# High casts behind the expert loop move to ScalarE by quarters, the row norm takes two passes, and first tiles are normed and turned ahead

### Which function is being tuned?

```python
def first_block(x, ...):        # norm, two attentions, then 32 experts (top 4 per token)
...
def swiglu(x, w13, w2):
    g, u = jnp.split(x @ w13, 2, axis=-1)
    return (jax.nn.silu(g) * u) @ w2

def layer_norm(x, g, b):
    xf = x.astype(F32)
    mu = jnp.mean(xf, -1, keepdims=True)
    var = jnp.mean(jnp.square(xf - mu), -1, keepdims=True)
    return ((xf - mu) * lax.rsqrt(var + LN_EPS) * g.astype(F32) + b.astype(F32)).astype(x.dtype)

def second_block(x, ...):       # 256 tokens x 1024, behind the experts
    h = x
    for i in range(DEPTH_2):    # i = 0: gated_deltanet, i = 1: moba_attention
...
        h = layer_norm(DEEPNORM_ALPHA * h + mix, ln1_g[i], ln1_b[i])
        h = layer_norm(DEEPNORM_ALPHA * h + swiglu(h, f_w13[i], f_w2[i]), ln2_g[i], ln2_b[i])
    return h
```

### What does the change do?

- ScalarE makes the high part of every weight load from the first feed-forward on, a quarter at a time (a half where the load has 6 blocks), and the high part of the turned tiles; VectorE subtracts to get the low part. TensorE waits for each quarter and for each half of a turned tile.
- The row norm takes two passes: (x - mean) times gain, then times the inverse deviation plus bias.
- The turn of the second gated tile stands inside a product of the first; the first tile's norm and turn stand behind it inside the second tile's last product. The first chunk of a feed-forward does gate and up for tile 0, then for tile 1. The second half of the output columns of a feed-forward finishes tile 0 before tile 1's last two pieces. The norm of tile 0 is queued ahead of the adds of tile 1.

The diff, cut to its core:

```diff
         return G_MOBA_OUT + 3 + (load - LOAD_MOBA_OUT), None
     layer = 0 if load < LOAD_MOBA else 1
     i = load - LOAD_FFN[layer]
+    if i == 0:
+        return G_FFN[layer] + 3, None
     if i < 12:
         return G_FFN[layer] + 2 * i + 2, None
...
+def parts_of(load):
+
+    return 4 if LOAD_SHAPES[load][0] % 4 == 0 else 2
+
+
+def parts_done(load, part):
+
+    return sum(parts_of(i) for i in range(LOAD_GDN_OUT, load)) + part + 1
+
+
+def gate_product(layer, j, tile):
+
+    return G_FFN[layer] + 4 * j + (2 * tile if j == 0 else tile)
+
+
+def up_product(layer, j, tile):
+
+    return G_FFN[layer] + 4 * j + (2 * tile + 1 if j == 0 else 2 + tile)
...
-            if tile == 0 and c:
-                events.append(("split", LOAD_MOBA + c + 1, 1))
+            events.append(("split", LOAD_MOBA + c + 1, 2 * tile))
             events.append(("half", c, tile, 1))
-            if tile and c < 5:
-                events.append(("split", LOAD_MOBA + c + 2, 0))
             if c >= 3 and step < 10:
                 events.append(("attend", step))
                 step += 1
+            events.append(("split", LOAD_MOBA + c + 1, 2 * tile + 1))
     while step < MOBA_UNITS + 2:
-        if step == 14:
-            events.append(("split", LOAD_MOBA_OUT + 1, 0))
         events.append(("attend", step))
+        if 11 <= step < 15:
+            events.append(("split", LOAD_MOBA_OUT + 1, step - 11))
...
+                part_, inside = divmod(k, kn // parts_of(load))
+                if inside == 0:
+                    pe.wait_ge(split_ready, parts_done(load, part_))
+
+            def turned_wait(first, tile, k):
+
+                if k % 4 == 0:
+                    pe.wait_ge(turn_done, first + 2 * tile + k // 4 + 1)
+
+            def second(g, lhs, load, kn, n, turned_at=None, between=None):
 
                 bank = g % GB
                 pe.wait_ge(gemm_free[bank], g // GB)
                 for k in range(kn):
+                    if between and k == between[0]:
+                        between[1]()
+                    if turned_at:
+                        turned_wait(*turned_at, k)
...
-            for tile in range(NT):
+            def turn_gated(tile):
+
                 pe.wait_ge(o_gated, tile + 1)
                 turn(4, tile, o_gated_rows)
-                pe.wait_ge(turn_done, TURN_GDN + 2 * tile + 2)
-                for n in range(2):
-                    second(G_GDN_OUT + 2 * tile + n, tok(tile), LOAD_GDN_OUT + n, KD, 512)
+
+            def turn_normed(i):
+
+                pe.wait_ge(ln_done, i + 1)
+                turn(5, i % 2, res)
+
+            def mixer_out(g, load, first, layer, between):
+
+                for tile in range(NT):
+                    for n in range(2):
+                        at = None
+                        if (tile, n) == (0, 1) and between:
+                            at = (KD // 2, between)
+                        if (tile, n) == (1, 1):
+                            at = (2, lambda: turn_normed(4 * layer))
+                        second(g + 2 * tile + n, tok(tile), load + n, KD, 512, (first, tile), at)
+
+            turn_gated(0)
+            mixer_out(G_GDN_OUT, LOAD_GDN_OUT, TURN_GDN, 0, lambda: turn_gated(1))
...
-                for j, n in enumerate(FFN_CHUNKS):
+                for tile in range(NT):
+                    for part_ in range(2):
+                        second(g + 2 * tile + part_, tok(tile), LOAD_FFN[layer] + part_, KD, 512,
+                               (TURN_LN1[layer], tile),
+                               (2, lambda: turn_normed(4 * layer + 1))
+                               if (tile, part_) == (0, 1) else None)
+                g += 4
+                for j, n in list(enumerate(FFN_CHUNKS))[1:]:
                     for part_ in range(2):
                         for tile in range(NT):
-                            if (j, part_) == (0, 0):
-                                pe.wait_ge(ln_done, 4 * layer + tile + 1)
-                                turn(5, tile, res)
-                                pe.wait_ge(turn_done, TURN_LN1[layer] + 2 * tile + 2)
                             second(g, tok(tile), LOAD_FFN[layer] + 2 * j + part_, KD, n)
                             g += 1
-                            if j and part_ == 0:
+                            if part_ == 0:
                                 turn_hidden(2 * j - 2 + tile)
...
+                def w2_piece(n, piece, tile):
+
+                    k0, k1 = W2_PARTS[piece]
+                    load = LOAD_FFN[layer] + 12 + 3 * n + piece
+                    i = g + 2 * n + tile
+                    if piece == 0:
+                        pe.wait_ge(gemm_free[i % GB], i // GB)
+                    s_ = slice(tile * P, (tile + 1) * P)
+                    kn = k1 - k0
+                    for k in range(kn):
+                        split_wait(load, k, kn)
+                        mm = exact(ps[:, i % GB, :],
+                                   (hid_high[:, k0 + k, s_], hid_low[:, k0 + k, s_]),
+                                   [part_place(load, a, kn, 512)[:, k, :] for a in range(2)],
+                                   start=(k0 + k == 0), stop=(k0 + k == 21))
+                    if piece == 2:
+                        mm.then_inc(gemm_ready, 1)
+                    elif tile:
+                        mm.then_inc(w2_used, 1)
+
+                for piece in range(3):
+                    if piece == 2:
+                        turn_hidden(10)
+                        turn_hidden(11)
+                    pe.wait_ge(hid_split, 12 * layer + 4 * (piece + 1))
+                    for tile in range(NT):
+                        w2_piece(0, piece, tile)
+                for tile in range(NT):
+                    w2_piece(1, 0, tile)
+                for tile in range(NT):
+                    w2_piece(1, 1, tile)
+                    if layer == 0 and tile:
+                        pe.wait_ge(ln_done, 3)
+                        turn(6, 0, res)
+                    w2_piece(1, 2, tile)
...
-                        if c == 0:
-                            pe.wait_ge(ln_done, 2 + tile + 1)
+                        if c == 0 and tile:
+                            pe.wait_ge(ln_done, 4)
                             turn(6, tile, res)
-                            pe.wait_ge(turn_done, TURN_MOBA_IN + 2 * tile + 2)
                         pe.wait_ge(gemm_free[g % GB], g // GB)
                     for k in range(4 * half, 4 * half + 4):
+                        if c == 0:
+                            turned_wait(TURN_MOBA_IN, tile, k)
...
             pe.wait_ge(mb_o, MOBA_UNITS)
             turn(7, 0, o_m)
             turn(7, 1, o_m)
-            for tile in range(NT):
-                pe.wait_ge(turn_done, TURN_MOBA_OUT + 2 * tile + 2)
-                for n in range(2):
-                    second(G_MOBA_OUT + 2 * tile + n, tok(tile), LOAD_MOBA_OUT + n, KD, 512)
+            mixer_out(G_MOBA_OUT, LOAD_MOBA_OUT, TURN_MOBA_OUT, 1, None)
             feed_forward(1)
...
                 k, n = LOAD_SHAPES[load]
                 if q == 0:
                     act.wait_ge(loaded2[load % len(RAW_SLOTS)], 16 * (load // len(RAW_SLOTS) + 1))
-                s_ = slice(k // 4 * q, k // 4 * q + k // 4)
+                    if load >= LOAD_GDN_OUT + 2:
+                        used_up(act, load - 2)
+                w = k // parts_of(load)
+                s_ = slice(w * q, w * q + w)
                 act.activation(part_place(load, 0, k, n)[:, s_, :], raw_place(load, k, n)[:, s_, :],
                                ACT.Copy).then_inc(pre_cast, 1)
+
+            def cast_load(load):
+
+                for q in range(parts_of(load)):
+                    cast_part(load, q)
+
+            def turn_high(first, tile):
+
+                for b in range(2):
+                    act.wait_ge(turned, first + 2 * tile + b + 1)
+                    act.activation(act_high[:, 4 * b:4 * b + 4, tile * P:(tile + 1) * P],
+                                   ps[:, 4 + 2 * tile + b, :].rearrange("p (k n) -> p k n", n=P),
+                                   ACT.Copy).then_inc(act_high_done, 1)
...
-                        read_out(act, g - 2)
+                        read_out(act, up_product(layer, j - 1, tile))
                     act.activation(silu_g[:, tile, 0:n], ps[:, g % GB, 0:n], ACT.Silu)\
                         .then_inc(gemm_free[g % GB], 1)
                     if j:
                         hidden_out(layer, i - 2)
+                    if tile:
+                        cast_load(LOAD_FFN[layer] + 2 * j + 2)
+                        cast_load(LOAD_FFN[layer] + 2 * j + 3)
+                cast_load(LOAD_FFN[layer] + 14)
...
+            def mixer_norm(layer):
+
+                first = LOAD_FFN[layer]
+                ln_squares(4 * layer)
+                cast_part(first, 0)
+                turn_high(TURN_LN1[layer], 0)
+                for q in range(1, 4):
+                    cast_part(first, q)
```

(196 more changed lines are left out.)

47 lines of the change are left out of this document (10 added, 37 removed).

### Where does the old version spend its time?

One profiled execution on the slowest core, in us unless ns is written; L12 is line 12 of the kernel. 1 busy time (PEld: TensorE's weight loads), 2 busy tenths in 40 slices (PEclk: granted clock), 3 DMA queues, 4 the chain that ended last, 5 costly groups with the idle time before them and its releaser, 6 DMA issues.

```text
span 2129.2 us, 25008 instructions
## 1 busy us (share of the span) xinstructions
PE 2012.5 (95%) x10104; PEld 1284.4 (60%) x10104; DVE 1052.4 (49%) x1645; ACT 369.9 (17%) x602; POOL 82.8 (4%) x107
## 2 busy tenths in 40 slices
PE   7989999999999999999999999999889997979997
PEld 5767776444444344443444437879768875767885
DVE  5654474333323333322333234667576766667765
ACT  3444351111011011010110112233101001210100
POOL 1210000000000000000000000105100000000000
PEclk9999998999999999999999999999989998999998
DMA  6433246999999999999999993322135453324561
GB/s 236 158 124 108 91 159 261 413 428 428 428 428 428 427 428 427 428 428 428 427 427 428 427 428 127 133 105 80 60 139 178 162 195 138 120 81 176 177 207 50
DMA packets 106448, 560.16 MB, mean 263 GB/s; under 512 B 5905, under 2 KB 11281, under 8 KB 81809
## 3 DMA queue, kind: packets, MB, share of 16 engines
q1 hardware_dynamic: 102528, 551.61, 64.7%
q10 hardware_dynamic: 3856, 7.67, 1.1%
HBM read 558.21 MB, written 1.05 MB: 263 GB/s over the span
## 4 chain that ended last, share of the span: by engine, by line
PE 59%; DMA 23%; DVE 10%; issue 3%; ACT 2%; POOL 2%; SPq 0%; ACTq 0%; POOLq 0%; DVEq 0%
DMA ring<-in_w_gate_up_dram 23%; PE ps L1008 12%; PE ps L743 9%; PE ps L744 8%; PE ps L745 8%; PE ps L1034 4%; PE ps L983 3%; PE ps L1089 2%; DVE split_w L1766 2%; PE ps L971 1%; PE ps L1097 1%; PE ps L803 1%; POOL small L691 1%; PE ps L1183 1%; PE ps L1169 1%
## 5 line engine op out<-in xcount | busy, mean ns | idle before, releaser
L1008 PE MATMUL ps<-ring,arena 128*64 128x512 f32 x2048 | 451.4, 595 | 10.2 <-DMA ring<-in_w_gate_up_dram 10.2
L1008 PEld LDWEIGHTS ps<-ring,arena 128*64 128x64 f32 x2048 | 142.6, 137 | 302.8 <-issue 275.5
L2142 DVE TENSOR_SCALAR arena<-ps 128x512 f32<-128x512 f32 x32 | 22.1, 692 | 506.7 <-PE ps L1008 506.7
L743 PE MATMUL ps<-split_w,act_parts 128*128 128x512 f32 (+1 forms) x544 | 218.5, 402 | 28.4 <-DVE act_parts L1725 28.4
L1034 PE MATMUL ps<-ring,arena 128*64 128x512 f32 x1024 | 226.8, 595 | 0.0
L744 PE MATMUL ps<-split_w,act_parts 128*128 128x512 f32 (+1 forms) x544 | 213.5, 392 | 0.0
L745 PE MATMUL ps<-split_w,act_parts 128*128 128x512 f32 (+1 forms) x544 | 212.6, 391 | 0.0
L1725 DVE TENSOR_TENSOR split_w<-ring,split_w 128x2048 fp32r<-128x2048 f32 (+2 forms) x88 | 188.9, 2147 | 3.0
L1034 PEld LDWEIGHTS ps<-ring,arena 128*64 128x64 f32 x1024 | 70.7, 137 | 133.3 <-issue 133.3
L983 PEld LDWEIGHTS ps<-arena 128*128 128x128 f32 x1056 | 129.9, 200 | 27.5 <-issue 27.5
L743 PEld LDWEIGHTS ps<-split_w,act_parts 128*128 128x128 f32 x544 | 107.5, 198 | 50.5 <-DVE act_parts L1725 30.9
(11 more groups left out here) (321 smaller groups left out, 2512.7 us busy)
## 6 DMA issues: line engine op xcount, KB each, us to landing
ring<-in_w_gate_up_dram SPq DMA_DIRECT2D x128, 2048.0 KB, 21.9
ring<-in_w_down_dram SPq DMA_DIRECT2D x64, 2048.0 KB, 19.8
ring<-in_f_w_dram SPq DMA_DIRECT2D x28, 2048.0 KB, 7.9
ring<-in_w_in_dram SPq DMA_DIRECT2D x14, 2048.0 KB, 7.9
ring<-in_a_w_in_dram SPq DMA_DIRECT2D x8, 2048.0 KB, 8.0
ring<-in_b_w_qkv_dram SPq DMA_DIRECT2D x6, 2048.0 KB, 8.0
ring<-in_f_w_dram SPq DMA_DIRECT2D x4, 1536.0 KB, 6.9
ring<-in_w_out_dram SPq DMA_DIRECT2D x2, 2048.0 KB, 10.4
```

Of the source, the lines that this page charges most:

```text
L743: pe.matmul(dst, lh, rh, start=start, stop=False)
L1008: mm = pe.matmul(ps[half, bank, :], xeT[:, 2 * c + j, :], w[:, j, at:at + 512], start=False, stop=(c == 3 and j == 1), skip_group_check=True)
L2142: dve.tensor_scalar(gate_c, ps[:, 1, :], 7.0, None, ALU.min).then_inc(m_gate, 1)
```

### How long did it take before?

| what | before |
| --- | --- |
| time, median of 3 runs | 2126.29 us |
| the profiled execution's own time | 2131.22 us |
| its span | 2129.2 us |
| TensorE busy over the span | 2012.5 us (95%) |
| VectorE | 1052.4 us (49%) |
| ScalarE | 369.9 us (17%) |
| GpSimd | 82.8 us (4%) |

### Faster or slower?

New time over old: 0.9725, so faster.

The changed kernel took 2069.9 us (median of 4 runs, 2067.43 to 2072.0), the kernel before in the same comparison 2128.89 us: a ratio of 0.9725, 95% interval 0.9713 to 0.9737. It is 59.0 us faster; 2083 us had been predicted, and the lower end of the range was 2071 us. In the runs further down, one execution with the casts back on VectorE (2885.91 us) and one with the output pieces in the old order (5143.43 us) were slow ones, and the medians leave them out; two later expectations still reckon with 9.9 and 3.6 us for these two kernels, figures that have them in.

A forecast was written before the change was run, and what follows sets the result against it. TensorE was taken to set the pace behind the expert loop, idling at stage passages. Savings of 26 us (passages), 8 us (end) and 9 us (clock) made 43 us: predicted 2083 us, range 2071 to 2101.

The forecast's parts named there:

- TensorE sets the pace, and the gain lies at the passages: Behind the expert loop: TensorE is busy all through a feed-forward and idle 40 us together in the three passages between stages.
- The forecast rival: At the 44 loads: ScalarE's in-order casts hold up its evictions, 1.05 us each, 46 us, about 2129 us; slower 0.03.
- About 14 of the 40 us of idle time stay: Three passages: tile 1's norm still ends some 3 us after tile 0's products, so about 14 us of idle remain.
- the term of 26 us saved: Three passages: of 40 us of TensorE idle time about 14 are kept, 26 us saved.
- Half of the clock comes back, 9 us: Passages: clocks of 0.85, 0.80 and 0.85 withhold about 19 us while TensorE works; fewer pauses return half, 9 us.
- Nothing changes inside the attention: Inside the feed-forward and the attention: no saving expected.
- The end saves 8 us: End of the kernel: only one tile's norm, in two passes, stays behind the last product; about 8 of 16 us saved.

### Why was the prediction wrong in size, and right in its direction?

The main cause of the 59.0 us is that TensorE no longer stands still where one stage passes to the next: twice from an output product over a norm to a feed-forward, and once from a feed-forward over a norm to the attention. In these three passages its idle time fell from 40.0 to 4.9 us, and the same matmuls, no longer run behind pauses, took 14.4 us less of busy time, at a mean granted clock of 0.97 to 0.98 where it had been 0.89. That is 49.5 us of the 61.6 us between the two traces. No single part of the change carries it. The chain from the last product of one stage to the first of the next was cut at several places in a row, and each cut has its own price. With one part undone alone the kernel took 2085.5 us (turns back behind the products they stood in: 15.6 us lost), 2078.5 us (high casts back on VectorE: 8.6 us), 2079.6 us (norm in three passes: 9.7 us) and 2073.4 us (output pieces in the old order: 3.5 us). With all four undone it took 2108.4 us, 38.5 us lost where the four singly make 37.4; with TensorE also waiting for half loads and whole turned tiles, 2120.1 us, 11.7 us more.

**TensorE sets the pace, and the gain lies at the passages: right.** The feed-forwards took 122.39 us before and 122.24 us after. The forecast rival, a ScalarE whose casts hold up the evictions there, did not come about in them: ScalarE went from 11.44 to 49.84 us busy in that stretch, and TensorE's idle time there stayed at 1.96 and 1.95 us. In the attention such casts did cost time, as told below.

**About 14 of the 40 us of idle time stay, since the second tile's norm ends some 3 us after the first tile's products: this step failed, and it is the largest miss.** 4.9 us stayed, so the term of 26 us saved measured 35.1. The 3 us was an estimate for which no row of the trace before was given. In the first passage of the changed kernel VectorE's timeline shows the two passes of the second tile's norm, the second one behind the inverse deviation:

```profile
1550.99 1.28 DVE L2502 SCALAR_TENSOR_TENSOR arena<-res,small,arena 128x1024 f32<-128x1024 f32 x1
1552.72 1.28 DVE L2506 SCALAR_TENSOR_TENSOR res<-arena,small 128x1024 f32<-128x1024 f32 x1 [0.45 <-POOL small L731]
```

The norm ends at 1554.0 us (1552.72 + 1.28). The chain of TensorE in that stretch has the first tile's turn at 1542.49 us and the second tile's at 1554.29 us, inside the first tile's second product, whose matmuls go on behind it:

```profile
1542.49 0.87 PE ps L800 x8
1554.29 0.87 PE ps L800 x8
1555.19 0.50 PE ps L766
```

The turn stands behind two of that product's eight blocks, so 18 of its 24 matmuls follow. VectorE finished the second tile's low parts at 1558.6 us (1557.33 + 1.28) and took up the finished product at 1559.70 us:

```profile
1557.33 1.28 DVE L1848 TENSOR_TENSOR act_parts<-ps,act_parts 128x512 fp32r<-128x512 f32 x2
1559.70 0.69 DVE L2553 TENSOR_TENSOR arena<-arena,ps 128x512 f32<-128x512 f32 x1 [1.09 <-PE ps L768]
```

So the norm ended some 5 us before the first tile's products did, not 3 us after, and TensorE went on without a wait. Of the 4.9 us that stayed, 2.9 lie ahead of the first output product, and 1.0 us, in the passage into the attention, is a wait of the second tile's turn for its norm. In the last passage 0.01 us of idle time is left.

Two parts of the change have no place in the forecast's term for the passages. The first tile now does both gate and up before the second tile is wanted, so the second tile's norm has two products above it. With the gate product alone above it, which ended at about 1552.9 us (1552.54 + 0.39 in TensorE's timeline), the parts at 1558.6 us would have come some 5.7 us late; this is an estimate from these times, as no run put that order back by itself. And only one pass stands behind the inverse deviation: with three passes put back, the three passages took 2.7, 4.5 and 2.2 us more.

**Half of the clock comes back, 9 us: the direction was right, the size short.** The busy time of the same matmuls fell by 14.4 us in the passages. (The forecast took about 19 us as withheld while TensorE worked; its rows give 20.) What a pause costs beyond itself is seen at the start of the first passage, where the change left two waits, 1.86 us ahead of TensorE's turns and 1.02 us behind them. The chain there has the turns, the second gap, and then matmuls 0.43 us apart, at a granted clock of 0.50:

```profile
1519.96 1.09 PE ps L800 x8
1521.05 1.02 issue
1522.07 0.76 PE ps L766
1522.84 0.43 PE ps L767
1523.26 0.43 PE ps L768
1523.69 0.43 PE ps L766
```

Where the matmuls follow the turns without a gap, as in the last passage, the timeline has them 0.23 us apart, at a granted clock of 1.00:

```profile
1846.80 0.40 PE L768 MATMUL ps<-split_w,act_parts 128*128 128x512 f32 x1
1847.04 0.39 PE L766 MATMUL ps<-split_w,act_parts 128*128 128x512 f32 x1
1847.26 0.39 PE L767 MATMUL ps<-split_w,act_parts 128*128 128x512 f32 x1
```

The two rates are those of 1.2 and 2.4 GHz. The Trainium skill, page "TensorE: Matmul & The Clock Gate", Part 1, puts it as "the default state is throttled, and activity releases the throttle"; this trace agrees, with the passages' clock at 0.89 while they held 9 to 17 us of pauses each and 0.97 to 0.98 once those were gone. The Trainium skill, in the section "Wait — 56ns, not 53.3ns?" of the page "TensorE: Matmul & The Clock Gate", gives 426.7 ns start to start for a matmul of 512 columns while cold and 215.7 ns once warm; the trace has 0.43 us and 0.23 us, so the slow one agrees and the fast one is a little longer here.

**Nothing changes inside the attention: wrong by 4.25 us.** It took 96.52 us before and 92.27 us after. TensorE's idle time in it stayed the same (11.23 and 11.18 us); its busy time fell from 85.29 to 81.09 us. Most of that belongs to the passage ahead of it: the kernel before enters the attention out of a pause of 3.16 us and the changed kernel without one, and the first 7 us, here of the kernel before and then of the changed kernel, ran at a granted clock of 0.58 and 1.00:

```profile
1787.80:1794.80 7.00, 7.00 (x21) 5.71 (x22) 0.26 (x2) 1.09 (x2) 0.00 (x0) 0.58 0.87 300
1750.73:1757.73 7.00, 7.00 (x36) 5.84 (x35) 4.08 (x7) 3.59 (x6) 0.00 (x0) 1.00 0.01 5
```

By these clocks the pause cost the kernel before about 2.9 of those 4.2 us (0.42 of 7.00 us), an estimate. The casts on ScalarE worked the other way: with them back on VectorE, and all else changed, the attention took 87.3 us, 5.1 us less than in the changed kernel. There ScalarE and VectorE work in turn on a short chain, and a cast of 1.05 us on one with a low part of 1.23 us behind it on the other stands in that chain. What made up for these 5.1 us is in part open: with all four parts undone and VectorE casting by quarters between the attention's steps it took 87.4 us, so those quarters are the likely help, but no run put the half loads back.

**The end saves 8 us: it saved 6.0.** From the last wait for a hidden tile to the end the traces have 53.72 and 47.71 us. TensorE's idle time there fell by 7.6 us (15.34 to 7.72), near the forecast, but its busy time rose by 1.6 us. Both kernels have the same two waits of 1.02 and 0.93 us for that tile; behind them the granted clock was 1.00 in the kernel before (2075.48 to 2080.00 us) and 0.58 in the changed kernel (2019.89 to 2024.00 us). Why the same pauses cost clock in one and not in the other, no run shows.

The sum by these terms: 43 us forecast; 9.1 more of idle time, 5.4 more of clock, 4.25 in the attention, 2.0 less at the end, and 1.5 us that the two traces already differ by ahead of the change's stretch, with 0.3 us in the feed-forwards. That gives 61.6 us, the difference of the two spans; the medians differ by 59.0 us. Some 9 us of the gain stay unassigned: the kernel with the four parts undone and the coarse waits, at 2120.1 us, still had VectorE's quarters and the first chunk by tile, and neither was undone by a run.

### What carries over to other kernels?

Where a tuned engine stops only at passages between stages, list the whole chain from the last product of one to the first of the next and shorten each link: here the gains of the links added to within a few microseconds (37.4 us by single runs, 38.5 us together), as links in a row would, and with 35.1 us less of pauses the matmuls of the passages also took 14.4 us less. Price the slack of the second tile from what now runs above it, not from what ran above it before. And work moved to an idle engine should stay off the stretches in which that engine is a link of a short chain: the same move gained 14.0 us at the passages (5.7 + 2.7 + 5.6) and lost 5.1 us in the attention.

### What was not expected of the hardware?

A pass of two operations over a row (scalar_tensor_tensor, 128x1024) took VectorE 1.28 us, against 1.22 us for a pass of one operation on two tensors: the second operation was nearly free. The cast of a quarter (128x1024) took VectorE 0.685 us and ScalarE 1.05 us, so ScalarE is the slower engine for it by half, and here still the better place at the passages, which took 14.0 us more with the casts on VectorE, though not in the attention, which took 5.1 us less.
